# Half-and-half units for the B sweep of a hybrid attention and MLP block on eight cores, with weight halves split four ahead

## Chip, cores and metric

One Trainium2 chip (trn2), eight cores, no communication between them. Each core computes 64 of the 512 tokens (every eighth) and reads all weights and all of x for itself. The metric is the device time of one execution in microseconds (us), taken from the slowest core.

## What is computed

One layer, in float32. The reference, cut to what matters:

```python
h = rmsnorm(x, g_attn)
proj = h @ w_in                      # q, k, v of 6 A heads, 4 B heads, 6 C heads, 128 columns each
out_a = dilated_attention(qa, ka, va, table_a)      # softmax, relative bias
out_b = diff_attention(qb, kb, vb, table_b, lam, lam_init, diff_subln_g)
out_c = stick_breaking_attention(qc, kc, vc)
x = x + concatenate([out_a, out_b, out_c]) @ w_out
h = rmsnorm(x, g_mlp)
x = x + square(relu(h @ w_mlp_in)) @ w_mlp_out
return rmsnorm(x, g_final)
```

x is 512 x 2048, w_in 2048 x 6144, w_out 2048 x 2048, w_mlp_in 2048 x 8192.

## The kernel before

**Two parts instead of one product.** A float32 operand is split into a rounded part ("hi", made by ScalarE, `split` at L527) and the rest ("lo", made by VectorE, `split` at L835). TensorE multiplies hi and lo at full rate and adds the results. Such a split is made for a *half*: 128 x 1024 numbers, half of a *unit* of 128 x 2048 (1 MiB), which is what one DMA loads.

**No keys are made.** The queries of the core are carried through the key weights and then multiplied with x itself. This runs in 48 steps, one for each block of 128 features and each head group in the order B, A, C; the *B sweep* is steps 0 to 15. In step r TensorE does, in this order (loop over STEPS in the tensor block):
- `project_q` for the q-weight halves that the table Q_BEFORE gives to this step, eight matmuls of 512 columns a half pair, so four for a half (only in the B sweep: 24 halves of `wqac` in 16 steps, two in most steps; the 8 halves of `wqb` come before step 0);
- `add_scores(r)`: 12 matmuls of x (hi and lo, a half of x serves two steps) with the carried queries of step r. It waits for `carried_lo(r)`;
- `carry(r + 2)`: the queries times the key tiles of step r + 2. A key tile is 128 x 128 of w_k, used unsplit from its unit; a B step takes 4 tiles, an A or C step 6.

Between them stand ScalarE's `carried_hi(r)` (L534) and VectorE's `carried_lo(r)` (L841), which turn what `carry(r)` left in PSUM into hi and lo.

**The order of the splits** is written by `first_order()`. Before `carried_hi(r)` and `carried_lo(r)` both engines work through all halves up to `BEFORE_CARRIED[r]`; the q-weight halves among them reach to `Q_BEFORE[r - 2] + 2`. `Q_BEFORE[r]` counts the halves that TensorE has multiplied when it reaches `add_scores(r)`, so with steps of two halves these are the halves of step r - 1; those of step r come behind `carried_hi(r)`. A half of x stands behind every odd r, followed by its square (ScalarE L562) and, behind the next split, by the sum of squares (VectorE L856). `w_parts` holds four split weight halves (SPLIT_RING): the split of half n waits until half n - 4 is multiplied. `x_parts` holds two halves of x.

**Loads.** SyncE issues one DMA for each unit, in the order in which `split_order()` first needs them (UNITS, numbers u), into eight slots of `raw` (four more come later). From u = 8 on, `slot_free(u)` waits until the unit that lies in the slot has been used: for a unit with splits until its last `lo` is made, for a unit of key tiles until the last step that reads it has carried (s_c), for x also until it has been squared. In the B sweep x comes as units of two halves, which serve four steps, and the B key tiles as units of 16 tiles, which serve four steps too. `x_own` (1 MiB, the core's own rows twice, `x_dup`) is loaded behind u = 10; ScalarE squares it (L577) beside half number 21. The bias rows (2 x 896 KB) are issued by ScalarE in step 12 (L622).

**After the B sweep** come the A and C sweeps (32 steps without q weights), 32 steps that weigh x by the probabilities and project with w_v, the output projection, and 16 chunks of the MLP, all fed through the same slots.

Of the kernel before, what the change touches and what calls it, by code (L numbers as in the profile page):

```python
# [25 lines left out]
P = 128  # L26
CORES = 8
SEQ = 512
D = 2048
# [3 lines left out]
NK = D // P  # L33
HEADS_A, HEADS_B, HEADS_C = 6, 4, 6
HEADS = HEADS_A + HEADS_B + HEADS_C
# [37 lines left out]
B_HALVES, Q_HALVES = 8, 32  # L73


Q_BEFORE = [B_HALVES + n for n in (0, 2, 3, 5, 6, 8, 10, 12, 14, 16, 18, 20, 22, 24, 24, 24)]
# [3 lines left out]
def tiles_through(step):  # L80

    return HEADS_B * (step + 1) if step < NK else HEADS_B * NK + 6 * (step + 1 - NK)


def q_half(n):

    return ("wqb", n // 2, n % 2) if n < B_HALVES else ("wqac", (n - B_HALVES) // 2, n % 2)


def first_order():  # L90

    order = [q_half(n) for n in range(B_HALVES)]
    before, w, x = [], B_HALVES, 0
    for r in range(NK):
        while r > 1 and w < min(Q_BEFORE[r - 2] + 2, Q_HALVES):
            order.append(q_half(w))
            w += 1
        if r == 2:
            order.append(("xt", 0, 1))
        if r == 0:  # L100
            order.append(("xt", 0, 0))
        before.append(len(order))
        if r > 1 and r % 2:
            order.append(("xt", (r + 1) // 4, (r + 1) // 2 % 2))
    return order, before


def split_order():
# [13 lines left out]
    for kind, i, h in first_order()[0]:  # L122
        if kind == "xt":
            use_x(2 * i + h)
        else:
            use(kind, 2 * i + h)
# [26 lines left out]
    return np.where(dist < half, dist, np.minimum(large, NUM_BUCKETS - 1))  # L153


def build(nc, wqb, wqac, wk, wv, wo, w_up, w_down, x_t, x_k, x_own, x_own_t, g_attn, g_final, bias_in, smalls, out):
    ctx = ExitStack()
    with ctx:
        def sb(name, shape, dtype=F32):
# [2 lines left out]
        def sem(name):  # L162
            return ctx.enter_context(nc.semaphore(name))
# [4 lines left out]

        def unit_of(half):

            return half[0], half[1]

        UNITS = list(dict.fromkeys(unit_of(half) for half in LOAD_ORDER))
        SOURCE = {"wqb": wqb, "wqac": wqac, "wk": wk, "wv": wv, "wo": wo, "up": w_up, "down": w_down,
                  "xt": x_t, "xk": x_k}
        UNIT = {ki: u for u, ki in enumerate(UNITS)}
        POS = {h: n for n, h in enumerate(ORDER)}
# [85 lines left out]
        def raw_half(half):  # L263

            kind, i, h = half
            return raw_of(UNIT[unit_of(half)])[:, 1024 * h:1024 * h + 1024]

        def raw_of(u):
            return raw[:, SLOT[u], :] if SLOT[u] < RAW_RING else extra[SLOT[u] - RAW_RING]
# [19 lines left out]
        s_xsq = sem("x_quarter_squared")  # L289
# [16 lines left out]
        s_c = sem("carried_in_psum")  # L306
# [93 lines left out]
        def width(r):  # L400

            return P * HEADS_B if r < NK else MAPS * NQ
# [22 lines left out]
        def by_query(t):  # L425
            return t.rearrange("p (k q) -> p k q", q=NQ)
# [9 lines left out]
        MLP.append(("down", CHUNKS - 1))  # L436

        FIRST, BEFORE_CARRIED = first_order()

        def splits_before(r):  # L440
# [5 lines left out]
        @block.sync  # L446
        def _(sp):
            sp.dma_start(ga, g_attn).then_inc(s_ga, 16)
            sp.dma_start(x_own_f, x_own_t).then_inc(s_own, 16)

            def slot_free(u):

                old = BEFORE[u]
                if old is not None:
                    kind, i = UNITS[old]
                    if kind == "wk":
                        sp.wait_ge(s_c, 4 * i + 4 if i < 4 else NK + (16 * (i - 4) + 15) // 6 + 1)
                    else:
                        sp.wait_ge(s_lo, SPLIT_OF[old])
                    if kind == "xt" and i < 4:  # L460
                        sp.wait_ge(s_xsq, 2 * i + 2)

            for u, (kind, i) in enumerate(UNITS):

                if u == EXTRA_FIRST[3]:
                    sp.wait_ge(s_kss, 1)
                if u == EXTRA_FIRST[1]:
                    sp.wait_ge(s_el, TILES_B)
                if u == EXTRA_FIRST[2]:
                    sp.wait_ge(s_pl[2], 4)  # L470
                if u == EXTRA_FIRST[0]:
                    sp.wait_ge(s_el, TILES)
                slot_free(u)
                if u == 0:

                    for part in range(2):
                        cols = slice(1024 * part, 1024 * part + 1024)
                        sp.dma_start(raw_of(0)[:, cols], wqb[0][:, cols]).then_inc(s_first[part], 16)
                    continue
                sp.dma_start(raw_of(u), SOURCE[kind][i % 4 if kind in ("xt", "xk") else i])\  # L480
                    .then_inc(s_raw[SLOT[u]], 16)
                if u == 10:
                    sp.dma_start(x_dup[:, :], x_own).then_inc(s_xdup, 16)
                if u == 24:
                    sp.dma_start(given[:, :], smalls).then_inc(s_small, 16)
            slot_free(G_FIN)
            sp.dma_start(g_fin, g_final.rearrange("(o c) -> o c", o=1).to_broadcast([NQ, D])).then_inc(s_gfin, 16)
            for n, g in enumerate((0, 2, 1, 3)):
                sp.wait_ge(s_done[n % 2], n // 2 + 1)
                sp.dma_start(out[:, 512 * g:512 * g + 512], final_rows[:, 512 * g:512 * g + 512]).then_inc(s_out, 16)  # L490
            sp.wait_ge(s_out, 64)
# [332 lines left out]
        def _(dve):  # L824
# [81 lines left out]
            for r in range(STEPS):  # L906
# [4 lines left out]
                s = r - NK  # L911
                if s == -2:
# [1 line left out]
                    dve.wait_ge(s_orstd, 1)  # L914
                    nc.vector.tensor_scalar(q_rows[:, 1024:1536], bank[Q_BANK[1]][:, :], own_rstd, None, ALU.mult)\
                        .then_inc(s_qr[1], 1)
                if s == -1:
                    dve.wait_ge(s_sqsum, 7)
                    nc.vector.tensor_tensor(sq_sum[:, 0:SEQ], sq_sum[:, 0:SEQ], sq_sum[:, SEQ:2 * SEQ], ALU.add)\
                        .then_inc(s_sqsum, 1)  # L920
                    dve.wait_ge(s_qt, 2)
                    nc.vector.tensor_scalar(q_ac[:, 0:6, :], by_query(bank[1][:, 0:384]), 1.0, None, ALU.mult)\
                        .then_inc(s_qa, 1)
# [92 lines left out]
            for n in range(WEIGHS):  # L1016
# [19 lines left out]
                if n in (8, 10):  # L1036
                    i = (n - 8) // 2
# [42 lines left out]
            for b in range(4):  # L1080
                dve.wait_ge(*MULTIPLIED["wo", NK - 4 + b, 1])
                r = x_dup[0:NQ, 512 * b:512 * b + 512]
# [68 lines left out]
        def _(pe):  # L1151
            def mm(o, a, b, start):
                return nc.tensor.matmul(o, a, b, start=start, stop=True, skip_group_check=True)  # L1153

            def ready(kind, i, h):

                pe.wait_ge(s_lo, POS[kind, i, h] + 1)
                return parts_of((kind, i, h))[0]

            def both_parts(o, stationary, w, first, start):  # L1160

                mm(o, stationary, w[:, 0, first:first + 512], start)
                return mm(o, stationary, w[:, 1, first:first + 512], False)
# [7 lines left out]
            def pair(t, k):  # L1171

                return t[:, k, :, :].rearrange("p t q -> p (t q)")
# [31 lines left out]

            def carry(r):

                for u in sorted({UNIT["wk", (tiles_through(r - 1)) // 16], UNIT["wk", (tiles_through(r) - 1) // 16]}):
                    pe.wait_ge(s_raw[SLOT[u]], 16 * LOADS[u])
                if r == 0:  # L1210

                    pe.wait_ge(s_qr[0], 1)
                    pe.wait_ge(s_qb, 1)
                if r >= 2:
                    pe.wait_ge(s_cl, r - 1)
                if r == NK:
                    pe.wait_ge(s_qa, 1)
                if r == 2 * NK:
                    pe.wait_ge(s_qc, 1)
                heads = HEADS_B if r < NK else 6  # L1220
                cols = width(r) // heads
                for h in range(heads):
                    n = tiles_through(r - 1) + h
                    w = raw_of(UNIT["wk", n // 16])[:, P * (n % 16):P * (n % 16) + P]
                    q = q_b[:, h, :] if r < NK else q_ac[:, (0 if r < 2 * NK else 6) + h, :]
                    last = mm(bank[4 + r % 2][:, cols * h:cols * h + cols], w, q, True)
                last.then_inc(s_c, 1)
# [71 lines left out]
            for n in range(B_HALVES):  # L1299
                project_q(n)  # L1300
            turn_q(0)
            carry(0)
            carry(1)
            pe.wait_ge(s_vals, 2)
            for r in range(STEPS):
# [3 lines left out]
                s = r - NK  # L1309
                if s in (-2, -1):  # L1310
                    turn_q(s + 3)
                if s == 1:
# [3 lines left out]
                    for b in range(NB):  # L1316
                        last = mm(bank[6][:, P * b:P * b + P], sq_sum[:, P * b:P * b + P], ones[:, :], True)
# [27 lines left out]
                if r + 2 < STEPS:  # L1345
                    carry(r + 2)
# [79 lines left out]
            for u in range(NK):  # L1426
                if u in (8, NK - 4):
                    pe.wait_ge(s_ml, 3 if u == 8 else 4)
                for h in range(2):
                    w = ready("wo", u, h)  # L1430
                    for i in range(2):
                        k, b = (u, 2 * h + i) if u < NK - 4 else (NK - 4 + 2 * h + i, u - NK + 4)
                        last = both_parts(bank[b][:, :], pair(own, k), w, 512 * i, k == 0)
# [155 lines left out]
```

## Time and profile before

| what | value |
|---|---|
| median of the timed runs | 783.91 us (2 runs: 776.75 and 791.07) |
| the profiled execution's own time | 759.76 us |
| its span, slowest core (core 5) | 758.0 us |
| spans of the eight cores | 750.3 to 758.0 us |
| busy in the span: TensorE, VectorE, ScalarE | 85%, 77%, 68% |
| DMA, mean | 300 GB/s, 227.70 MB |

The profile is of one execution. The span runs from the first to the last instruction on the core; 1.76 us of the execution's time lie outside of it. The granted clock is a share of 2.4 GHz: 1.00 is 2.4 GHz, 0.50 is 1.2 GHz. The DMA share is the mean busy share of the core's 16 DMA engines.

### The profile page before, as it was taken

How to read it: one execution, taken by the hardware profiler on the slowest of the kernel's cores; microseconds unless marked ns; L12 is line 12 of the kernel's file. 1: busy time of each engine (PE TensorE's matmuls, PEld its weight loads, DVE VectorE, ACT ScalarE, POOL GpSimd, SP SyncE). 2: the span in 40 equal slices, each digit the busy share in tenths (PEclk: the TensorE clock that was granted, in tenths of full speed). 3: DMA queues.
4: the chain of work that ended last, by engine and by line, in shares of the span. 5: the costliest groups of instructions: out<-in, count | busy, mean ns of one | idle time of the engine just before them, and what ended most of it. 6: DMA issues, size and time to landing. Idle time of an engine off the chain costs nothing.

```text
span 758.0 us, 9051 instructions; the slowest of 8 cores (750.3 to 758.0 us)
## 1 busy us (share of the span) xinstructions
PE 647.8 (85%) x3362; PEld 499.4 (66%) x3362; DVE 584.3 (77%) x645; ACT 515.2 (68%) x640; POOL 4.9 (1%) x13
## 2 busy tenths in 40 slices
PE   4788899999999999969777999987877777777775
PEld 2577789999989989946565666654444444444442
DVE  3677754766739798879798999988787778778775
ACT  4767544545557787668677999967776666767674
POOL 0000010000000000000000000000000000000000
PEclk9999999999989999998989999999999999999999
DMA  8999899866876788989989999999999999999992
GB/s 260 340 339 334 267 273 324 281 219 219 269 241 214 227 255 282 297 275 299 345 272 334 343 351 342 329 337 345 346 346 329 345 339 348 329 339 349 336 343 52
DMA packets 32683, 227.70 MB, mean 300 GB/s; under 512 B 3728, under 2 KB 3856, under 8 KB 5440
## 3 DMA queue, kind: packets, MB, share of 16 engines
q1 hardware_dynamic: 31648, 225.10, 88.9%
q10 hardware_dynamic: 992, 2.03, 1.1%
q8 instruction: 27, 0.44, 0.2%
q14 instruction: 16, 0.13, 0.1%
HBM read 226.53 MB, written 0.58 MB: 300 GB/s over the span
## 4 chain that ended last, share of the span: by engine, by line
PE 42%; DMA 36%; DVE 11%; ACT 7%; issue 3%; SPq 1%; ACTq 0%; DVEq 0%
PE bank L1153 41%; DMA work<-w_down 18%; DMA raw<-w_up 9%; DVE w_parts L835 7%; DMA raw<-w_down 4%; ACT w_parts L527 4%; DMA raw<-wqac 3%; DMA raw<-wqb 2%; ACT x_parts L527 1%; DVE work L856 1%; ACT work L562 1%; DVE work L1097 0%; DVE x_parts L835 0%; PE bank L1253 0%; DVE carried_ring L1018 0%
## 5 line engine op out<-in xcount | busy, mean ns | idle before, releaser
L835 DVE TENSOR_TENSOR w_parts<-raw,w_parts 128x1024 fp32r<-128x1024 f32 x250 | 296.7, 1221 | 58.9 <-ACT w_parts L527 58.4
L527 ACT ACTIVATE w_parts<-raw 128x1024 fp32r<-128x1024 f32 x250 | 253.6, 1052 | 75.3 <-DMA raw<-w_down 26.6
L1153 PE MATMUL bank<-w_parts,own_stationary 128*128 128x512 f32 x768 | 226.0, 431 | 50.9 <-DVE w_parts L835 50.2
L1153 PEld LDWEIGHTS bank<-w_parts,own_stationary 128*128 128x128 f32 x768 | 138.8, 198 | 131.0 <-DVE w_parts L835 103.2
L1153 PE MATMUL bank<-w_parts,hidden 128*128 128x512 f32 x512 | 146.9, 420 | 30.9 <-DVE w_parts L835 27.7
L1153 PEld LDWEIGHTS bank<-w_parts,hidden 128*128 128x128 f32 x512 | 88.6, 190 | 83.8 <-DVE w_parts L835 69.0
L835 DVE TENSOR_TENSOR w_parts<-work,w_parts 128x1024 fp32r<-128x1024 f32 x102 | 120.6, 1222 | 22.1 <-ACT w_parts L527 21.9
L527 ACT ACTIVATE w_parts<-work 128x1024 fp32r<-128x1024 f32 x102 | 103.9, 1052 | 32.1 <-DMA work<-w_down 15.8
L1153 PE MATMUL bank<-carried_ring,x_parts 128*128 128x384 f32 (+6 forms) x576 | 91.3, 309 | 1.5 <-DVE carried_ring L841 1.5
L1153 PEld LDWEIGHTS bank<-carried_ring,x_parts 128*128 128x128 f32 x576 | 86.3, 194 | 4.8 <-issue 1.6
L534 ACT ACTIVATE carried_ring<-bank,small 128x384 fp32r<-128x384 f32 (+1 forms) x48 | 29.5, 616 | 72.5 <-PE bank L1153 72.4
L841 DVE SCALAR_TENSOR_TENSOR carried_ring<-bank,small,carried_ring 128x384 fp32r<-128x384 f32 (+1 forms) x48 | 31.6, 660 | 49.5 <-ACT carried_ring L534 49.3
L1153 PE MATMUL bank<-probs_hi,x_parts 128*128 128x512 f32 (+3 forms) x256 | 62.4, 317 | 2.7 <-issue 1.6
L1153 PEld LDWEIGHTS bank<-probs_hi,x_parts 128*128 128x128 f32 x256 | 45.5, 189 | 5.9 <-issue 1.9
L1153 PE MATMUL bank<-q_of_a_and_c,raw 128*128 128x64 f32 x352 | 46.0, 282 | 0.0
L835 DVE TENSOR_TENSOR x_parts<-raw,x_parts 128x1024 fp32r<-128x1024 f32 x30 | 36.7, 1223 | 10.3 <-ACT x_parts L527 10.1
L1153 PEld LDWEIGHTS bank<-q_of_a_and_c,raw 128*128 128x128 f32 x352 | 43.3, 198 | 0.0
L1153 PE MATMUL bank<-probs_lo,x_parts 128*128 128x512 f32 (+3 forms) x128 | 41.3, 322 | 0.0
L1153 PE MATMUL bank<-w_parts,carried_ring 128*128 128x256 f32 x256 | 36.8, 287 | 0.7 <-DVE work L991 0.7
L714 ACT ACTIVATE carried_ring<-bank,small 128x512 fp32r<-128x512 f32 x32 | 22.0, 687 | 17.3 <-PE bank L1153 17.3
L1153 PEld LDWEIGHTS bank<-w_parts,carried_ring 128*128 128x128 f32 x256 | 32.3, 189 | 0.8 <-issue 0.8
L527 ACT ACTIVATE x_parts<-raw 128x1024 fp32r<-128x1024 f32 x30 | 31.6, 1052 | 0.0
(157 smaller groups left out, 397.6 us busy)
## 6 DMA issues: line engine op xcount, KB each, us to landing
raw<-w_up SPq DMA_DIRECT2D x43, 1024.0 KB, 32.7
raw<-w_down SPq DMA_DIRECT2D x42, 1024.0 KB, 32.3
work<-w_down SPq DMA_DIRECT2D x22, 1024.0 KB, 32.1
work<-w_up SPq DMA_DIRECT2D x21, 1024.0 KB, 30.9
raw<-wk SPq DMA_DIRECT2D x15, 1024.0 KB, 14.2
raw<-wv SPq DMA_DIRECT2D x13, 1024.0 KB, 6.9
raw<-wqac SPq DMA_DIRECT2D x12, 1024.0 KB, 17.1
raw<-wo SPq DMA_DIRECT2D x11, 1024.0 KB, 8.4
```

The costliest lines, as they stand in the source:

```text
L527: nc.scalar.activation(parts[:, 0, :], raw_half(half), ACT.Copy).then_inc(s_hi, 1)
L534: nc.scalar.activation(carried[:, r % CARRIED_RING, 0, 0:width(r)], bank[4 + r % 2][:, 0:width(r)], ACT.Copy, scale=ga[:, r % NK:r % NK + ...
L562: nc.scalar.activation(sq_new if j else sq_sum, raw_half(ORDER[n]), ACT.Square).then_inc(s_xsq, 1)
L714: nc.scalar.activation(weighted[:, n % Y_RING, :, 0, :], by_query(bank[Y_BANK[n % Y_RING]][:, :]), ACT.Copy, scale=ga[:, n % NK:n % NK + 1 ...
L835: nc.vector.tensor_tensor(parts[:, 1, :], src, parts[:, 0, :].bitcast(F32), ALU.subtract)\
L841: nc.vector.scalar_tensor_tensor(lo, bank[4 + r % 2][:, 0:width(r)], ga[:, r % NK:r % NK + 1], hi.bitcast(F32), ALU.mult, ALU.subtract).th ...
L856: nc.vector.tensor_tensor(sq_sum, sq_sum, sq_new, ALU.add).then_inc(s_sqsum, 1)
L1153: return nc.tensor.matmul(o, a, b, start=start, stop=True, skip_group_check=True)
```

## The change

In the B sweep a unit now holds one half of x (two feature blocks) and the eight key tiles of the same two steps ("xb", eight units instead of four of x and four of key tiles; the bytes are the same). Its slot is free when the half is split, squared and both steps have carried. The q-weight halves are split up to `Q_BEFORE[r - 2] + 4`. The second half of x moves in front of the second pair of weight halves. `x_own` is loaded behind u = 12. The last addition of squares now falls into step 16, so the fold of the two halves of the sum (L919 before) moves from step 15 to step 16 behind `carried_lo(16)`. The host lays the arrays out to match.

```diff
     for r in range(NK):
-        while r > 1 and w < min(Q_BEFORE[r - 2] + 2, Q_HALVES):
+        while r > 1 and w < min(Q_BEFORE[r - 2] + 4, Q_HALVES):
+            if w == B_HALVES + 2:
+                order.append(("xt", 0, 1))
             order.append(q_half(w))
             w += 1
-        if r == 2:
-            order.append(("xt", 0, 1))
...
         def unit_of(half):
-            return half[0], half[1]
+            kind, i, h = half
+            return ("xb", 2 * i + h) if kind in ("xt", "wk") and i < 4 else (kind, i)
...
+        def key_tile(n):
+            if n < HEADS_B * NK:
+                return UNIT["xb", n // 8], 1024 + P * (n % 8)
+            return UNIT["wk", n // 16], P * (n % 16)
...
                     if kind == "wk":
-                        sp.wait_ge(s_c, 4 * i + 4 if i < 4 else NK + (16 * (i - 4) + 15) // 6 + 1)
+                        sp.wait_ge(s_c, NK + (16 * (i - 4) + 15) // 6 + 1)
                     else:
                         sp.wait_ge(s_lo, SPLIT_OF[old])
-                    if kind == "xt" and i < 4:
-                        sp.wait_ge(s_xsq, 2 * i + 2)
+                    if kind == "xb":
+                        sp.wait_ge(s_c, 2 * i + 2)
+                        sp.wait_ge(s_xsq, i + 1)
...
-                if u == 10:
+                if u == 12:
                     sp.dma_start(x_dup[:, :], x_own).then_inc(s_xdup, 16)
...
-                if s == -1:
+                if s == 0:
                     dve.wait_ge(s_sqsum, 7)
...
-                for u in sorted({UNIT["wk", (tiles_through(r - 1)) // 16], UNIT["wk", (tiles_through(r) - 1) // 16]}):
+                for u in sorted({key_tile(n)[0] for n in (tiles_through(r - 1), tiles_through(r) - 1)}):
                     pe.wait_ge(s_raw[SLOT[u]], 16 * LOADS[u])
```

ScalarE at the start of the B sweep. `carried_ring<-bank` is `carried_hi` (the x2 is of steps 0 and 1, the next of step 2, and so on), `w_parts<-raw` a split of a q-weight half, `x_parts<-raw` one of x, `work<-raw` the square of that x. Before:

```order
L534 ACTIVATE carried_ring<-bank,small 128x512 x2
L527 ACTIVATE w_parts<-raw 128x1024 x2
L527 ACTIVATE x_parts<-raw 128x1024
L562 ACTIVATE work<-raw 128x1024
L534 ACTIVATE carried_ring<-bank,small 128x512
L527 ACTIVATE w_parts<-raw 128x1024 x2
L534 ACTIVATE carried_ring<-bank,small 128x512
L527 ACTIVATE x_parts<-raw 128x1024
L562 ACTIVATE work<-raw 128x1024
L527 ACTIVATE w_parts<-raw 128x1024
L534 ACTIVATE carried_ring<-bank,small 128x512
```

The same place now (the lines are numbered 9 higher in the changed file):

```order
L543 ACTIVATE carried_ring<-bank,small 128x512 x2
L536 ACTIVATE w_parts<-raw 128x1024 x2
L536 ACTIVATE x_parts<-raw 128x1024
L571 ACTIVATE work<-raw 128x1024
L536 ACTIVATE w_parts<-raw 128x1024 x2
L543 ACTIVATE carried_ring<-bank,small 128x512
L536 ACTIVATE w_parts<-raw 128x1024 x2
L543 ACTIVATE carried_ring<-bank,small 128x512
L536 ACTIVATE x_parts<-raw 128x1024
L571 ACTIVATE work<-raw 128x1024
L536 ACTIVATE w_parts<-raw 128x1024
L543 ACTIVATE carried_ring<-bank,small 128x512
```

Before, `carried_hi(2)` has two weight splits in front of it and `carried_hi(3)` four; now four and six. Every later carried step has the weight halves of two more places in front of it, until none are left.

VectorE around the end of the B sweep. `carried_ring<-bank,small,carried_ring` is `carried_lo` (128x512 in the B sweep, 128x384 from step 16), L856 (now L865) adds a square to the sum, L919 (now L928) folds the sum. Before, from the last x half of the B sweep to step 16:

```order
L835 TENSOR_TENSOR x_parts<-raw,x_parts 128x1024
L835 TENSOR_TENSOR w_parts<-raw,w_parts 128x1024
L856 TENSOR_TENSOR work<-work 128x1024
L835 TENSOR_TENSOR w_parts<-raw,w_parts 128x1024
L841 SCALAR_TENSOR_TENSOR carried_ring<-bank,small,carried_ring 128x512
L915 TENSOR_SCALAR work<-bank,small 128x512
L841 SCALAR_TENSOR_TENSOR carried_ring<-bank,small,carried_ring 128x512
L919 TENSOR_TENSOR work<-work 128x512
L922 TENSOR_SCALAR q_of_a_and_c<-bank 128x384
L835 TENSOR_TENSOR x_parts<-raw,x_parts 128x1024
L841 SCALAR_TENSOR_TENSOR carried_ring<-bank,small,carried_ring 128x384 x2
```

Now:

```order
L844 TENSOR_TENSOR w_parts<-raw,w_parts 128x1024 x2
L850 SCALAR_TENSOR_TENSOR carried_ring<-bank,small,carried_ring 128x512
L844 TENSOR_TENSOR x_parts<-raw,x_parts 128x1024
L850 SCALAR_TENSOR_TENSOR carried_ring<-bank,small,carried_ring 128x512
L924 TENSOR_SCALAR work<-bank,small 128x512
L850 SCALAR_TENSOR_TENSOR carried_ring<-bank,small,carried_ring 128x512
L932 TENSOR_SCALAR q_of_a_and_c<-bank 128x384
L844 TENSOR_TENSOR x_parts<-raw,x_parts 128x1024
L865 TENSOR_TENSOR work<-work 128x1024
L850 SCALAR_TENSOR_TENSOR carried_ring<-bank,small,carried_ring 128x384
L928 TENSOR_TENSOR work<-work 128x512
L850 SCALAR_TENSOR_TENSOR carried_ring<-bank,small,carried_ring 128x384
```

The last two weight splits have moved in front of the last x half, the last addition stands behind the first x split of the A sweep, in front of `carried_lo(16)`, and the fold behind it. TensorE's own order of matmuls is unchanged; only the slots that it waits for differ.

## Rows read from the trace of the kernel before

**Rows 1.** Span and mean granted clock of two of the cores.

```profile
core 3: 755.7 us, clock 0.976
...
core 5: 758.0 us, clock 0.975
```

**Rows 2.** Windows by stage, core 5: busy PE, PEld, DVE, ACT, POOL; clock, DMA share, GB/s.

```profile
32.00:113.00 81.00, 73.30 (x448) 64.21 (x448) 58.33 (x59) 51.12 (x63) 2.93 (x1) 1.00 0.94 307
113.00:217.00 104.00, 103.39 (x818) 103.26 (x817) 62.74 (x115) 50.69 (x88) 0.15 (x1) 0.95 0.81 264
...
410.00:730.00 320.00, 264.94 (x998) 165.23 (x998) 268.08 (x251) 239.96 (x264) 0.00 (x0) 0.99 1.00 341
```

**Rows 3.** Timeline of TensorE: start, length, matmuls [idle before, who ended it].

```profile
78.83 2.02 PE L1153 MATMUL bank<-carried_ring,x_parts 128*128 128x512 f32 x12
...
81.55 2.09 PE L1153 MATMUL bank<-w_parts,own_stationary 128*128 128x512 f32 x8
83.49 2.02 PE L1153 MATMUL bank<-carried_ring,x_parts 128*128 128x512 f32 x12
...
86.68 1.20 PE L1153 MATMUL bank<-w_parts,own_stationary 128*128 128x512 f32 x4 [0.23 <-DVE w_parts L835]
88.95 1.21 PE L1153 MATMUL bank<-w_parts,own_stationary 128*128 128x512 f32 x4 [1.07 <-DVE w_parts L835]
90.00 2.03 PE L1153 MATMUL bank<-carried_ring,x_parts 128*128 128x512 f32 x12
...
113.07 1.77 PE L1153 MATMUL bank<-carried_ring,x_parts 128*128 128x384 f32 x12
```

**Rows 4.** Waits between 32 and 113 us: engine, line, who released it: us, times, longest.

```profile
PE bank L1153 <- DVE w_parts L835: 7.7, 10, 1.1
...
ACT w_parts L527 <- DMA raw<-wqac: 4.7, 3, 3.8
```

**Rows 5.** Timeline of ScalarE (ACT) and VectorE (DVE), one step with x.

```profile
82.42 1.05 ACT L527 ACTIVATE x_parts<-raw 128x1024 fp32r<-128x1024 f32 x1
...
84.32 1.99 ACT L527 ACTIVATE w_parts<-raw 128x1024 fp32r<-128x1024 f32 x2
...
85.40 1.23 DVE L835 TENSOR_TENSOR w_parts<-raw,w_parts 128x1024 fp32r<-128x1024 f32 x1 [0.67 <-ACT w_parts L527]
...
86.54 1.22 DVE L856 TENSOR_TENSOR work<-work 128x1024 f32<-128x1024 f32 x1
...
87.67 1.22 DVE L835 TENSOR_TENSOR w_parts<-raw,w_parts 128x1024 fp32r<-128x1024 f32 x1
...
88.81 0.74 DVE L841 SCALAR_TENSOR_TENSOR carried_ring<-bank,small,carried_ring 128x512 fp32r<-128x512 f32 x1
```

**Rows 6.** Three of the loads, each with its issue time and time to landing.

```profile
L480 SPq DMA_DIRECT2D raw<-x_t x1: 327/327/327, 18.4 to 18.4; - x1
...
DMA to landing us min/median/max: 21.7/21.7/21.7
...
L480 SPq DMA_DIRECT2D raw<-wqac x1: 328/328/328, 66.6 to 66.6; - x1
...
DMA to landing us min/median/max: 14.3/14.3/14.3
...
L480 SPq DMA_DIRECT2D raw<-x_t x1: 484/484/484, 84.5 to 84.5; - x1
...
DMA to landing us min/median/max: 15.2/15.2/15.2
```

**Rows 7.** Windows: the B sweep's loads, the dip, the bias rows, a throttled stretch.

```profile
36.00:80.00 44.00, 38.91 (x226) 33.38 (x226) 34.92 (x36) 30.81 (x39) 0.00 (x0) 1.00 1.00 338
80.00:84.00 4.00, 4.00 (x27) 3.56 (x26) 1.92 (x3) 2.16 (x3) 0.00 (x0) 1.00 0.36 123
...
88.00:118.00 30.00, 27.75 (x192) 25.68 (x192) 17.24 (x23) 13.26 (x17) 3.09 (x1) 1.00 0.94 275
...
208.00:212.00 4.00, 4.00 (x20) 4.00 (x20) 1.46 (x3) 1.28 (x3) 0.00 (x0) 0.50 1.01 350
```

More of the change, by code:

```diff
@@ L153, in bucket_of_distance, with build @@
     return np.where(dist < half, dist, np.minimum(large, NUM_BUCKETS - 1))
-def build(nc, wqb, wqac, wk, wv, wo, w_up, w_down, x_t, x_k, x_own, x_own_t, g_attn, g_final, bias_in, smalls, out):
+def build(nc, wqb, wqac, xb, wk, wv, wo, w_up, w_down, x_t, x_k, x_own, x_own_t, g_attn, g_final, bias_in, smalls, out):
     ctx = ExitStack()
@@ L169, in unit_of @@
         def unit_of(half):
-            return half[0], half[1]
+            kind, i, h = half
+            return ("xb", 2 * i + h) if kind in ("xt", "wk") and i < 4 else (kind, i)
         UNITS = list(dict.fromkeys(unit_of(half) for half in LOAD_ORDER))
-        SOURCE = {"wqb": wqb, "wqac": wqac, "wk": wk, "wv": wv, "wo": wo, "up": w_up, "down": w_down,
+        SOURCE = {"wqb": wqb, "wqac": wqac, "xb": xb, "wk": wk, "wv": wv, "wo": wo, "up": w_up, "down": w_down,
                   "xt": x_t, "xk": x_k}
@@ L265, in raw_half @@
             kind, i, h = half
-            return raw_of(UNIT[unit_of(half)])[:, 1024 * h:1024 * h + 1024]
+            part = h if unit_of(half)[0] != "xb" else 0 if kind == "xt" else 1
+            return raw_of(UNIT[unit_of(half)])[:, 1024 * part:1024 * part + 1024]
+        def key_tile(n):
+            if n < HEADS_B * NK:
+                return UNIT["xb", n // 8], 1024 + P * (n % 8)
+            return UNIT["wk", n // 16], P * (n % 16)
         def raw_of(u):
@@ L479, in _ @@
                     continue
-                sp.dma_start(raw_of(u), SOURCE[kind][i % 4 if kind in ("xt", "xk") else i])\
+                sp.dma_start(raw_of(u), SOURCE[kind][i % 4 if kind in ("xt", "xk") else i - 4 if kind == "wk" else i])\
                     .then_inc(s_raw[SLOT[u]], 16)
-                if u == 10:
+                if u == 12:
                     sp.dma_start(x_dup[:, :], x_own).then_inc(s_xdup, 16)
@@ L920, in _ @@
                         .then_inc(s_sqsum, 1)
+                if s == -1:
                     dve.wait_ge(s_qt, 2)
@@ L1222, in carry @@
                 for h in range(heads):
-                    n = tiles_through(r - 1) + h
-                    w = raw_of(UNIT["wk", n // 16])[:, P * (n % 16):P * (n % 16) + P]
+                    u, first = key_tile(tiles_through(r - 1) + h)
+                    w = raw_of(u)[:, first:first + P]
                     q = q_b[:, h, :] if r < NK else q_ac[:, (0 if r < 2 * NK else 6) + h, :]
@@ L1536 @@
                     .reshape(12, P, D)),
-        "wk": lay(np.concatenate([k_tiles[:, :, first:last].transpose(0, 2, 3, 1).reshape(-1, P, P)
-                                  for first, last in ((HEADS_A, HEADS_A + HEADS_B), (0, HEADS_A),
-                                                      (HEADS_A + HEADS_B, HEADS))])
-                  .reshape(16, 16, P, P).transpose(0, 2, 1, 3).reshape(16, P, D)),
+        "xb": lay(np.concatenate([x.reshape(SEQ, 8, 2, P).transpose(1, 3, 2, 0).reshape(8, P, 1024),
+                                  k_tiles[:, :, HEADS_A:HEADS_A + HEADS_B].transpose(0, 2, 3, 1).reshape(8, 8, P, P)
+                                  .transpose(0, 2, 1, 3).reshape(8, P, 1024)], axis=2)),
+        "wk": lay(np.concatenate([k_tiles[:, :, :HEADS_A], k_tiles[:, :, HEADS_A + HEADS_B:]])
+                  .transpose(0, 2, 3, 1).reshape(12, 16, P, P).transpose(0, 2, 1, 3).reshape(12, P, D)),
         "wv": lay(w_v.reshape(8, 2, P, 2, 1024).transpose(3, 0, 2, 1, 4).reshape(16, P, D)),
```

## The prediction

> **What bounds the kernel now.** I read the spans of the cores first: core 5 is the slowest, 758.0 us [rows 1]. Then the windows by stage [rows 2]. From 410 us on the DMA engines are busy all the time (share 1.00, 341 GB/s) and the stage lasts as long as its bytes take. From 113 to 217 us, the A and C sweeps, TensorE is busy for 103.39 of 104 us and the DMA share is 0.81. The B sweep, which the change touches, is neither: 73.30 of 81 us on TensorE, a DMA share of 0.94. Third, the waits of that window [rows 4]: TensorE stood still 7.7 us in 10 waits, all for VectorE's split of a q-weight half. Fourth, the timelines of one pair of steps. On TensorE the scores of step 9 start at 78.83, the matmuls of the next two weight halves at 81.55, the scores of step 10 at 83.49, those of step 11 at 90.00 [rows 3]. Scores and the next carry take 81.55 - 78.83 = 2.72 us, two weight halves 83.49 - 81.55 = 1.94, a step 4.66, a pair 9.32. The pair took 90.00 - 78.83 = 11.17, so 1.85 were lost, of which 0.23 + 1.07 = 1.30 are idle time and 0.55, 0.27 for each wait, a slower restart. The reason stands on the other engines [rows 5]: behind `carried_hi` ScalarE makes x and its square (82.42 to 84.32) and only then the two weight halves; VectorE follows with split, sum of squares, split (85.40, 86.54, 87.67), and TensorE starts the second half at 88.95, when the last of them is made. TensorE, ScalarE and VectorE run in a circle here, each waiting for work that could have been done a step earlier.
>
> **What the split four ahead removes.** The halves of step r + 1 now stand in front of `carried_hi(r)`. They need only slots of the split ring whose halves were multiplied before the scores of step r - 2, so ScalarE can make them while TensorE still works on step r - 2 and r - 1. The circle is cut. All 10 waits are of this kind: 7.7 + 10 x 0.27 = 10.4 us; I take 10.3, since the shorter waits also restart a little faster. TensorE's own pace then sets the sweep if the others keep up. ScalarE per pair: x and square 1.90, four weight halves 4 x 1.00, two `carried_hi` at about 0.7, together 7.3 of 9.32. VectorE: x 1.23, sum 1.22, four halves 4 x 1.22, two `carried_lo` at 0.74, together 8.8 of 9.32 [rows 5]. That is tight but under TensorE's pace, and the splits have a step in hand.
>
> **What it adds.** Splits that stand in front of `carried_hi(r)` also hold it up. In step 2 four instead of two weight splits come first: ScalarE gets to `carried_hi(2)` 2.0 us later, VectorE too; there TensorE is just ahead, and I count 0.1 us. From then on the place costs nothing unless a unit of weights lands late: then ScalarE waits with `carried_hi(r)` behind it, VectorE with `carried_lo(r)`, and TensorE with the scores of step r. From the landing of the unit it takes, as in rows 5, 88.81 + 0.74 - 84.32 = 5.23, say 5.3 us, to the scores of a step with x.
>
> **Loads.** The bytes are the same and the engines were already busy: 338 GB/s at share 1.00 from 36 to 80 us [rows 7]. Unit 9 landed at 18.4 + 21.7 = 40.1, unit 21 at 66.6 + 14.3 = 80.9 [rows 6]; between them lie 13 transfers (12 units and the own rows), 3.14 us each. Three units serve a pair of steps: 9.42 us against TensorE's 9.32. So the loads are as close as VectorE. Position by position: unit 15 (weights of step 8) lands at 40.1 + 7 x 3.14 = 62.1, which allows the scores of step 8 at 67.4; unit 21 (weights of step 12) lands at 80.9 and allows those of step 12 at 86.2. TensorE without stalls reaches step 12 at about 86.2 as well: before, it stood there 8.5 us later, with 8 of the 10 waits behind it. Cost: 0, with no reserve. If a transfer took the 3.8 us that 275 GB/s give [rows 7], the 13 would cost 13 x 0.66 = 8.6 us; at the pace of the row, nothing. I take the row of the same stretch.
>
> The finer units make this possible. A slot with a pair of steps is free after two steps instead of four, so unit 23 is issued after the splits of step 8 and not at 81.8. The dip between 80 and 84 us (share 0.36, 123 GB/s [rows 7]) goes, 2.5 us of transfer are won ahead of the A sweep. Moving the own rows two units back brings units 11 and 12, of which the second carries the keys of step 6, 3.1 us forward; ScalarE's square of them (some 2 us for a tile twice as wide as rows 5's) now stands ahead of `carried_hi(6)`, with that step's reserve of about 2 us to hide in. Without this cover it costs up to 2 us.
>
> **The end of the sweep.** The bias rows (1.83 MB) are issued in step 12. While they run, the engines moved 275 GB/s [rows 7]. The x of the A sweep is unit 25: it landed at 84.5 + 15.2 = 99.7 before [rows 6]. Now at most four units stand between 80.9 and it: 4 x 3.14 gives 93.5, and 4.19 + 1.83 MB at 275 GB/s 102.8. I take 99.8, between the ends and as before. Behind it stand ScalarE's 1.05, VectorE's split 1.23, the sum 1.22 (the one that the change puts ahead of `carried_lo(16)`) and 0.7: step 16 can start at 104.0. TensorE alone would be there at 113.07 - 10.3 = 102.8. Loss 1.2, with ends of 0 and 4.2. The fold of the sum moves behind `carried_lo(16)`; it is needed one step later, under TensorE's matmuls: 0.
>
> The Trainium skill ("DMA: Bandwidth & Descriptors", Queues, rings and completion order) says that each DMA engine takes turns between the queues that have work. By that rule the loads would get half the rate while the bias rows last, some 11 us at 338 GB/s, and unit 25 would land near 99; an estimate beside my 99.8. Its "HBM Reference" (Specifications) gives about 358 GB/s to a core whose neighbour streams too. By it a transfer would take 2.93 us and the loads would have 0.2 x 13 = 2.7 us in hand at step 12; the row of this kernel, 338 GB/s with all cores loading, speaks against it.
>
> **Sum.** 10.3 - 0.1 - 0 - 1.2 = 9.0 us at the start of the A sweep. What follows is the same program on the same bytes. Up to 410 us the DMA share is below 1 [rows 2], and loads are issued as slots come free, so the transfers move with TensorE; the full stretch begins 9 us earlier and ends 9 us earlier. The profiled execution took 759.76 us, the median of the runs shown is 783.91, 24.2 more; the program is the same, so I carry the shift over unchanged. 759.76 - 9.0 = 750.8; on the median 783.91 - 9.0 = 774.9.
>
> **Rivals.**
> - *The loads bind the sweep.* If a transfer takes 3.5 us (300 GB/s), 13 x 0.36 = 4.7 us of the gain go: 4.3 us, 779.6. For it: 9.42 against 9.32 per pair, and VectorE at 8.8. Against: the row with 338 GB/s.
> - *More than forecast.* Core 5 spent 10 us at the lower clock (0.50, the 1.2 GHz level) in the middle of the C sweep, right behind unbroken work [rows 7], and that costs it about 5 us; core 3 ended at 755.7 [rows 1]. If no core has such a stretch on its path, 2 to 5 us more go: gain 13, 771. Beyond 2% it comes only if the median of new runs also lies nearer to the profiled execution.
> - *The gain is taken back.* The sweep is shorter, but the saturated end does not start earlier since the loads of the middle stages do not follow: 783.9. Against: a share of 0.81 [rows 2] leaves them room. The same number if the splits do not run ahead after all, because something else keeps ScalarE.
> - *Slower: the weight splits block `carried_hi`.* With the eight cores now asking without the pause at 80 us, the rate could fall further than the rows show, say to 4.9 us a transfer (215 GB/s). Each late unit then holds `carried_hi` and with it the scores: 13 x 1.76 = 22.9 us against 9.0 won, 797.8. The point from which it decides is 275 GB/s (3.8 us a unit), where the 9 us are used up. For it: the bias rows show that rate at the end of the sweep. Against: 338 GB/s over 44 us.
>
> **How the numbers follow.** Forecast 0.52, loads bind 0.16, more 0.16, taken back 0.08, slower 0.08. The measurement can tell about 2%, 15.7 us. Of "more" a half and of nothing else comes beyond that on the fast side: 0.08; of "slower" 0.06 beyond it; 0.86 within. The range: the sum's own bounds are gains of 10.3 and 4; the rivals reach from 13 to 0. On the profiled execution that is 747 to 760, on the median 771 to 784. The runs shown lie between 759.76 and 791.07, so the median of new ones can lie at either; I let the range reach from 747, the profiled execution with the larger gain, to 786, two above no change.
>
> **What would show it.** Right: the waits of TensorE for q-weight splits in the B sweep fall from 7.7 us to under 1.5; a pair of steps takes 9.3 to 9.5 us; step 16 starts at 103 to 105 us; SyncE's loads show no dip near 80 us; the rest of the timeline is the old one shifted. The loads bind: `carried_hi` is late behind ScalarE's waits for `raw<-wqac`, more than the 4.7 us of before [rows 4]. Wrong: step 16 later than 109 us, or step 16 early and the last transfer not.

## Result and profile after

The changed kernel takes 755.81 us in the median of 11 runs (751.07 to 775.51), the kernel before 767.85 in the median of the 10 runs beside it. The ratio is 0.9855 with a 95% interval of 0.9815 to 0.9895: 11.1 us less, between 8.1 and 14.2. The profiled execution took 754.97 us, 4.8 less than that of before. Executions in which the cores of one die stood at a lower clock for a long stretch are left out of the ratio but pull both medians up, and the two cores in such a stretch are left out of the stage times given for e3 and e11.

The spans of cores 4 to 7 and the window views of the slowest core, 7 (busy PE, PEld, DVE, ACT, POOL; clock, DMA share, GB/s), answer to [rows 1, 2]:

```profile
core 4: 742.7 us, clock 0.982
core 5: 750.4 us, clock 0.972
core 6: 738.8 us, clock 0.977
core 7: 753.2 us, clock 0.972
```

```profile
32.00:103.00 71.00, 70.34 (x441) 63.41 (x441) 57.24 (x59) 52.36 (x64) 2.22 (x1) 1.00 1.00 322
103.00:207.00 104.00, 103.26 (x810) 102.99 (x809) 63.23 (x116) 50.53 (x87) 0.87 (x1) 0.94 0.85 281
...
310.00:340.00 30.00, 24.01 (x118) 17.48 (x116) 24.12 (x27) 21.71 (x29) 0.00 (x0) 1.00 0.74 253
340.00:400.00 60.00, 48.72 (x194) 35.59 (x193) 52.70 (x56) 44.23 (x55) 0.00 (x0) 0.89 0.95 321
400.00:720.00 320.00, 264.82 (x1010) 165.50 (x1009) 269.70 (x252) 240.70 (x265) 0.00 (x0) 1.00 1.00 342
```

In the B sweep TensorE is busy for 70.34 of 71 us and the DMA share is 1.00. The saturated end begins some ten us earlier: the last ten us with a low DMA share are 380 to 390 before (core 5) and 370 to 380 now (core 7).

```profile
380.00:390.00 10.00, 6.81 (x18) 5.36 (x19) 9.35 (x9) 5.43 (x7) 0.00 (x0) 0.66 0.68 233
...
370.00:380.00 10.00, 5.85 (x19) 4.36 (x18) 9.59 (x11) 6.22 (x10) 0.00 (x0) 0.83 0.73 278
```

TensorE's timeline in the B sweep, the same pair of steps as [rows 3] and the two places of interest beside it:

```profile
41.49 2.14 PE L1163 MATMUL bank<-carried_ring,x_parts 128*128 128x512 f32 x12 [0.66 <-DVE carried_ring L850]
...
77.91 2.02 PE L1163 MATMUL bank<-carried_ring,x_parts 128*128 128x512 f32 x12
...
80.63 2.09 PE L1163 MATMUL bank<-w_parts,own_stationary 128*128 128x512 f32 x8
82.56 2.02 PE L1163 MATMUL bank<-carried_ring,x_parts 128*128 128x512 f32 x12
...
87.22 2.02 PE L1163 MATMUL bank<-carried_ring,x_parts 128*128 128x512 f32 x12
...
103.78 1.77 PE L1163 MATMUL bank<-carried_ring,x_parts 128*128 128x384 f32 x12
```

A pair takes 87.22 - 77.91 = 9.31 us instead of 11.17, and the two weight halves are one unbroken group. Step 16 starts at 103.78 (before: 113.07 on core 5, 113.29 on core 7). The waits between 32 and 103 us, beside [rows 4]:

```profile
ACT w_parts L536 <- DMA raw<-wqac: 4.1, 6, 1.2
...
ACT x_parts L536 <- DMA raw<-x_t: 3.4, 1, 3.4
...
PE bank L1163 <- DVE carried_ring L850: 0.7, 1, 0.7
```

On core 7 TensorE has one wait left, 0.66 us for `carried_lo(2)`. Cores 0 and 1 have it too, cores 4 and 6 wait 0.30 and 0.27 there and the other three hardly at all; at step 16 core 1 waits 0.45 and core 3 0.60 for `carried_lo(16)`. ScalarE waits for loads six times for weights and once for the x of the A sweep, but in front of work that is not yet due. That x (unit 25) and the windows that answer to [rows 6, 7]:

```profile
L489 SPq DMA_DIRECT2D raw<-x_t x1: 328/328/328, 76.3 to 76.3; - x1
...
DMA to landing us min/median/max: 22.6/22.6/22.6
```

```profile
60.00:80.00 20.00, 20.00 (x124) 18.11 (x123) 17.56 (x18) 15.30 (x17) 0.00 (x0) 1.00 0.99 346
80.00:84.00 4.00, 4.00 (x24) 3.53 (x24) 2.84 (x4) 3.70 (x5) 0.00 (x0) 1.00 0.98 346
88.00:110.00 22.00, 22.00 (x170) 21.27 (x168) 10.74 (x18) 6.94 (x11) 3.09 (x1) 1.00 0.99 277
196.00:200.00 4.00, 4.00 (x18) 4.00 (x18) 0.46 (x1) 0.00 (x0) 0.00 (x0) 0.50 1.01 338
```

The dip near 80 us is gone, unit 25 lands at 76.3 + 22.6 = 98.9, and the bias rows press the rate to 277 GB/s as before. The last row is a place of the C sweep at the lower clock (0.50, the 1.2 GHz level).

**Where the time went, core by core.** From the starts of the matmuls in the timelines of all eight cores I took four places: the first scores (step 0), the scores of step 16, the first weighing of x, the first matmul of w_down. The mean over the eight cores, in us:

| kernel | to step 0 | step 0 to 16 (B) | 16 to weighing (A, C) | to w_down | w_down to end | span |
|---|---|---|---|---|---|---|
| before | 32.1 | 81.0 | 103.7 | 181.1 | 356.2 | 754.2 |
| changed | 32.4 | 71.7 | 105.5 | 180.7 | 356.8 | 747.2 |
| e1, split order only | 32.8 | 76.8 | 107.6 | 180.9 | 358.0 | 756.1 |
| e2, units only | 32.5 | 79.2 | 103.7 | 180.8 | 357.3 | 753.5 |
| e4, delay before 16 | 31.9 | 80.8 | 107.3 | 180.9 | 356.2 | 757.1 |
| e5, 1 MiB more | 32.3 | 77.7 | 105.8 | 180.9 | 355.0 | 751.6 |
| e7, two ahead in step 2 | 32.3 | 71.8 | 109.0 | 180.6 | 358.6 | 752.5 |
| e8, four late slots | 32.3 | 72.1 | 105.3 | 180.5 | 348.4 | 738.7 |
| e9, two late slots | 32.0 | 72.3 | 104.6 | 180.9 | 350.2 | 740.0 |
| e10, before with late slots | 32.2 | 81.3 | 106.1 | 181.0 | 347.3 | 747.9 |

The B sweep is 9.3 us shorter (on the cores of the changed kernel it takes 71.0 to 72.5); as step 0 comes 0.3 later, step 16 comes 9.0 earlier. The A and C sweeps are either about 102.5 us or longer by what a stretch at the lower clock costs: 4.8 us where it lasted 10.2 us (cores 4 and 5 before), 7.4 where it lasted 17.1 (cores 0, 5 and 7 after). Between the cores without such a stretch in the C sweep the span fell from 753.0 to 744.1, by 8.8. Cores 2 and 3 of the profile after stood at a granted clock of 0.81 for 154 us of the MLP; without them it is 743.1, 9.9 less.

### The profile page after: what moved, and what is told of

Same layout as the page of the kernel before. It is cut to its first block, busy times and chain, and to the rows that moved or that the text cites. A ratio compares the mean times of both kernels' runs of the same rounds, so it can differ in the third digit from the quotient of the medians.

```text
span 753.2 us, 9055 instructions; the slowest of 8 cores (738.8 to 753.2 us)
## 1 busy us (share of the span) xinstructions
PE 650.5 (86%) x3362; PEld 501.7 (67%) x3362; DVE 583.0 (77%) x645; ACT 516.2 (69%) x640; POOL 4.9 (1%) x13
## 4 chain that ended last, share of the span: by engine, by line
DMA 41%; PE 40%; DVE 11%; ACT 5%; issue 2%; SPq 0%; ACTq 0%; DVEq 0%
PE bank L1163 40%; DMA work<-w_down 18%; DMA raw<-w_up 12%; DVE w_parts L844 7%; DMA raw<-w_down 4%; DMA raw<-x_t 4%; ACT w_parts L536 3%; DMA raw<-wqb 2%; DVE x_parts L844 1%; ACT x_parts L536 1%; DVE work L1107 0%; PE bank L1263 0%; DVE carried_ring L1028 0%; DVE x_own_rows L1093 0%; DVE hidden L1117 0%
## 5 line engine op out<-in xcount | busy, mean ns | idle before, releaser
L1163 PE MATMUL bank<-w_parts,own_stationary 128*128 128x512 f32 x768 | 221.5, 423 | 44.5 <-DVE w_parts L844 44.0
L1163 PEld LDWEIGHTS bank<-w_parts,own_stationary 128*128 128x128 f32 x768 | 134.9, 193 | 123.5 <-DVE w_parts L844 96.9
L1163 PE MATMUL bank<-carried_ring,x_parts 128*128 128x384 f32 (+6 forms) x576 | 93.4, 314 | 0.8 <-DVE carried_ring L850 0.7
L1163 PEld LDWEIGHTS bank<-carried_ring,x_parts 128*128 128x128 f32 x576 | 88.3, 198 | 4.7 <-DVE carried_ring L850 1.4
L1163 PEld LDWEIGHTS bank<-w_parts,carried_ring 128*128 128x128 f32 x256 | 32.3, 189 | 0.8 <-issue 0.8
## 6 DMA issues: line engine op xcount, KB each, us to landing
raw<-w_up SPq DMA_DIRECT2D x43, 1024.0 KB, 32.3
work<-w_down SPq DMA_DIRECT2D x22, 1024.0 KB, 31.9
work<-w_up SPq DMA_DIRECT2D x21, 1024.0 KB, 32.4
```

## Experiments

**e1, the split order alone.** The old units with the new `first_order()` and the fold in step 16:

```diff
-        while r > 1 and w < min(Q_BEFORE[r - 2] + 2, Q_HALVES):
+        while r > 1 and w < min(Q_BEFORE[r - 2] + 4, Q_HALVES):
+            if w == B_HALVES + 2:
+                order.append(("xt", 0, 1))
...
-        if r == 2:
-            order.append(("xt", 0, 1))
```

> The split order of the change with the old units (x and key tiles apart, own rows behind u = 10). Theory (the split order cuts the circle, the units only let the loads keep up): TensorE's waits for q-weight splits nearly vanish, but the weight units stand one place later in the load order than in the change, so that carried_hi waits behind them: from step 0 to step 16 74 us (before 81.0, changed kernel 71.7, mean over the cores), about 7 of the 9.3 us; time 0.988 to 0.992 of before. Rival (the finer units make the gain): 79 us or more.

Measured: 76.8 us, ratio 0.9941 (0.9913 to 0.9968), between theory and rival. Its core 0, waits and timeline:

```profile
ACT w_parts L527 <- DMA raw<-wqac: 4.4, 2, 4.0
...
PE bank L1154 <- DVE carried_ring L841: 4.2, 2, 3.5
```

```profile
53.36 3.78 PE L1154 MATMUL bank<-carried_ring,x_parts 128*128 128x512 f32 x12 [3.52 <-DVE carried_ring L841]
```

The waits for weight splits are gone, as expected, and one wait of 3.52 us for `carried_lo(4)` has come (2.0 to 4.1 us on the eight cores): ScalarE stands at a weight unit that has not landed (4.0 us) with `carried_hi(4)` behind it. What I had not priced is what follows: the same 12 matmuls take 3.78 us instead of 2.02, at the lower clock. So 4.2 of the 9.3 us, not 7. This is the blocking of which the slower rival spoke, at a small size.

**e2, the units alone.** The new units with the old `first_order()`, own rows behind u = 10.

> The finer units with the old split order (two halves ahead, own rows behind u = 10). Theory: the circle of ScalarE, VectorE and TensorE stays, 80.5 to 81.5 us from step 0 to step 16, ten waits of TensorE for q-weight splits with about 7.7 us, ratio to before 1.00. Rival (finer units make the gain): 77 us or less.

Measured: 79.2 us, ratio 0.9984 (0.9954 to 1.0015), again between theory and rival. Core 0, the waits and two of the rows that repeat:

```profile
PE bank L1162 <- DVE w_parts L844: 5.6, 10, 1.1
```

```profile
74.28 1.20 PE L1162 MATMUL bank<-w_parts,own_stationary 128*128 128x512 f32 x4 [0.23 <-DVE w_parts L844]
76.55 1.19 PE L1162 MATMUL bank<-w_parts,own_stationary 128*128 128x512 f32 x4 [1.07 <-DVE w_parts L844]
```

The circle stays, but its first turns are shorter: no wait of ScalarE for weights is left (4.7 us before, [rows 4]). So I put the 1.8 us down to late weights and not to the circle. Both parts together give 9.3, alone 4.2 and 1.8: each needs the other.

**e3, the own rows behind u = 10 again.**

```diff
-                if u == 12:
+                if u == 10:
```

> The changed kernel with the own rows loaded behind u = 10 again. Theory (units 11 and 12 land 3.1 us later, 12 carries the keys of step 6 and had a small reserve): 0.3 to 1.5 us more from step 0 to step 16 than the 71.7 of the changed kernel. Rival (the loads have room there): under 0.3 us.

Cores 0 to 5 take 71.8 to 72.1 us, 72.0 in the mean: 0.27 more than the changed kernel. That is on the border between theory and rival and less than the 1.6 us by which the cores of the changed kernel differ, so the cost isn't shown. The late keys are: on cores 0, 2 and 5 TensorE waits 0.6 to 1.0 us since the keys of step 6 have not landed, and those three have no wait in step 2. Core 0:

```profile
51.75 1.16 PE L1163 MATMUL bank<-q_of_b,raw 128*128 128x128 f32 x8 [1.00 <-DMA raw<-xb]
```

**e4, a delay of known size.** The 6 matmuls that carry step 16 are made eight times.

```diff
-                for h in range(heads):
+                for h in [*range(heads)] * (8 if r == NK else 1):
```

> The changed kernel; the 6 matmuls that carry step 16 are made 8 times (the same result, 7 x 1.3 = 9.1 us more on TensorE at the start of the A sweep). Theory (what follows the B sweep moves as a whole, and the saturated end starts when the middle lets it): the spans of cores without a stretch at the lower clock in the C sweep are 8 to 9.5 us longer than in the changed kernel, the time is that of the kernel before within 2 us. Rival (the saturated end takes back a part): less than 5 us longer.

The delay shows whole, 80.8 - 71.7 = 9.1 us, and the stages behind it are as long as before: to w_down 180.9, to the end 356.2. The ratio is 0.9987 (0.9955 to 1.0019). The two cores without a stretch at the lower clock in the C sweep have a mean span of 752.4, 8.2 above those of the changed kernel. So 8.2 of the 9.1 us come through there, and the rival, less than 5, falls.

**e5, one more load.** 1 MiB more in two halves behind u = 13, into columns that nobody reads; the bias rows and the clearing of the scores wait for it.

```diff
+                if u == 13:
+                    for first in (2048, 5632):
+                        sp.dma_start(work[:, first:first + 1024], w_down[0][:, 0:1024]).then_inc(s_more, 16)
```

> The changed kernel with 1 MiB more behind u = 13, into columns nobody reads. Theory of the prediction (the loads are as close as VectorE, no reserve at steps 8 and 12): step 16 starts 2.5 to 3.1 us later after step 0, 74.2 to 74.8 us. Rival (the loads have a reserve, the sweep runs at TensorE's pace): under 0.7 us later, 72.4 or less.

Measured 77.7, 6.0 us more, twice what the theory allowed. Core 0:

```profile
65.02 2.08 PE L1169 MATMUL bank<-q_of_b,raw 128*128 128x128 f32 x8 [4.75 <-DMA raw<-xb]
```

```profile
32.00:60.00 28.00, 27.96 (x171) 24.98 (x171) 25.28 (x25) 23.28 (x30) 0.00 (x0) 1.00 1.01 308
60.00:80.00 20.00, 15.25 (x77) 13.35 (x77) 11.99 (x13) 11.83 (x14) 0.00 (x0) 0.83 1.00 344
```

There is no reserve, as I held. But one transfer costs twice its length: the rate was 308 GB/s instead of 338 while it ran (0.84 MB less in 28 us, 2.5 us of transfer), TensorE waits 4.75 us for the keys of step 8 and not for a split (3.0 to 4.2 on the other cores), and behind the wait it runs at the lower clock for a while (0.83 in the mean of the window). On five of the cores TensorE also waits 0.7 to 1.5 us for `carried_lo(16)`.

**e7, two halves ahead in step 2.**

```diff
-        while r > 1 and w < min(Q_BEFORE[r - 2] + 4, Q_HALVES):
-            if w == B_HALVES + 2:
-                order.append(("xt", 0, 1))
+        while r > 1 and w < min(Q_BEFORE[r - 2] + (2 if r == 2 else 4), Q_HALVES):
...
+        if r == 2:
+            order.append(("xt", 0, 1))
```

> The changed kernel, but only two halves ahead in front of carried_hi(2), four from step 3. Theory (the 0.66 us that TensorE waits for carried_lo(2), with its restart, is the price of the two splits moved in front of it): no wait there, from step 0 to step 16 70.9 us instead of 71.7; time within 1 us of the changed kernel. Rival (the sweep pays for it elsewhere, as the splits then come late in step 3): 71.7 or more.

The wait in step 2 is gone, and the sweep is no shorter: 71.8 in the mean, 71.0 to 72.8. The profiled execution took 756.68 us, 1.7 more than that of the changed kernel. Core 4:

```profile
104.73 1.79 PE L1163 MATMUL bank<-carried_ring,x_parts 128*128 128x384 f32 x12 [0.93 <-DVE carried_ring L850]
```

On cores 0 and 4 TensorE now comes to step 16 before its x, and waits 0.9 us; on cores 1 and 7 it waits 0.1 us or less, on the other four not at all. My theory for the front was right, and on cores 0 and 4 the loads take the gain at the other end. That doesn't account for the whole mean: on cores 3 and 5 step 0 takes 6.7 us instead of 4.7 to 5.2, at the lower clock, and core 2 loses 0.9 behind a weight split in step 8. Cores 6 and 7 take 71.0. Its profile has a stretch at the lower clock in the C sweep on all eight cores (109.0).

**e11, e7 with the bias rows four steps later.**

```diff
-                if s == -4:
+                if s == 0:
```

> e7_two_ahead_in_step_2 with the bias rows issued behind carried_hi(16) instead of carried_hi(12). Theory (without a wait in step 2 TensorE comes to step 16 before its x, whose load shares the engines with the bias rows): the wait of 0.9 us for carried_lo(16) goes, 70.9 to 71.1 us from step 0 to step 16; the bias rows then land in time for step 24 or hold it up by up to 3 us. Rival (the x of the A sweep is late for other reasons): the wait stays, 71.7.

Of six cores, four take 70.6 to 71.0 us, TensorE's own pace, two 71.6 and 72.6; none waits at step 16. The x of step 16 on core 0 here, and on core 4 of e7:

```profile
L489 SPq DMA_DIRECT2D raw<-x_t x1: 328/328/328, 75.0 to 75.0; - x1
...
DMA to landing us min/median/max: 17.7/17.7/17.7
...
L489 SPq DMA_DIRECT2D raw<-x_t x1: 328/328/328, 76.1 to 76.1; - x1
...
DMA to landing us min/median/max: 24.5/24.5/24.5
```

It lands at 92.7 instead of 100.6. So the bias rows on the same DMA engines are what makes that x late. The price comes later and is higher than I expected, on core 0:

```profile
134.82 1.12 PE L1263 MATMUL bank<-ident,work 128*128 128x128 f32 x4 [4.09 <-DVE work L876]
136.25 3.20 PE L1163 MATMUL bank<-carried_ring,x_parts 128*128 128x384 f32 x12 [0.32 <-DVE carried_ring L850]
```

TensorE waits 4.1 us for the logits that need the bias, then runs at the lower clock (3.20 us for 12 matmuls that take 1.77), and the A and C sweeps take 111 us and more. Step 12 is the better place.

**e8 and e9, slots for the end.** e4 says that the end starts when the middle lets it, and between 310 and 340 us the DMA share is only 0.74. The x parts and the probabilities are not used once the last x has been weighed, so their room takes four (e8) or two (e9) more units from u = 80 on:

```diff
-RAW_RING, EXTRA = 8, 4
+RAW_RING, EXTRA = 8, 8
...
+        early = ExitStack()
+        x_parts = early.enter_context(nc.sbuf_tensor("x_parts", [P, 2, 2, 1024], F32R))
+        p_hi = early.enter_context(nc.sbuf_tensor("probs_hi", [P, PASSES * PASS_COLS], F32R))
+        p_lo = early.enter_context(nc.sbuf_tensor("probs_lo", [P, PASSES * PASS_COLS], F32R))
+        early.close()
+        late = sb("late_slots", [P, 4, 2048])
...
+        EXTRA_FIRST = {3: UNIT["wk", 4] + 8, 1: UNIT["wk", 4] + 21, 0: UNIT["wk", 4] + 30, 2: UNIT["wk", 4] + 44, 4: 80, 5: 81, 6: 82, 7: 83}
...
+                if u == EXTRA_FIRST[4]:
+                    sp.wait_ge(s_y, WEIGHS)
```

> The changed kernel with four more slots once the last x has been weighed (step n = 31, 312 us): units 80 to 83 and their successors lie where x_parts and the probabilities were. Theory (from there the saturated end begins when slots let it; the DMA engines are idle for 10.9 us between 310 and 400 us): 7 to 10 us less, ratio to before 0.972 to 0.977. Rival (the end runs at VectorE's pace, or the loads of the end are not what it waits for): under 3 us less, 0.981 or more.

> As e8_four_late_slots with two more slots (x_parts only). Theory: two units of 3.07 us each go forward, the stretch from the first down matmul to the end is 5 to 6.1 us shorter than in the changed kernel (356.5); with four slots 8 to 10. Rival: both the same, under 3.

e8: 745.78 us, ratio 0.9742 (0.9692 to 0.9791). From the first w_down matmul to the end 348.4 us, 8.4 less than in the changed kernel; e9 350.2, 6.6 less, a little more than the 6.1 of two transfers (its profiled execution took 744.37 us). In e8 the third and fourth slot give only 1.8 more: from 310 to 400 us the DMA share is 0.97 in e9 (core 2) and 1.00 in e8 (core 3), so there is little idle time left for them to fill. The windows of e8, core 4:

```profile
310.00:320.00 10.00, 8.36 (x54) 7.20 (x53) 7.87 (x12) 7.71 (x12) 0.00 (x0) 1.00 0.96 333
320.00:330.00 10.00, 8.78 (x43) 6.34 (x43) 7.50 (x8) 5.14 (x8) 0.00 (x0) 1.00 1.01 342
330.00:340.00 10.00, 7.03 (x20) 5.45 (x19) 8.24 (x9) 6.91 (x9) 0.00 (x0) 0.66 1.00 351
```

```profile
370.00:400.00 30.00, 22.37 (x81) 16.42 (x80) 26.80 (x28) 20.70 (x27) 0.00 (x0) 0.84 0.99 340
```

**e10, the kernel before with the late slots.** The edit of e8 in the kernel before.

> The kernel before with the four late slots alone. Theory (the two changes act at separate places, each shifts what follows): from step 0 to step 16 81.0 as before, from the first down matmul to the end 348 to 349 instead of 356.2; ratio to before 0.987 to 0.991, and this ratio times that of the change (0.9855) is about that of both together (0.9742). Rival (the late slots only serve a kernel that comes early to the MLP): under 3 us, 0.996 or more.

The B sweep takes 81.3 as before, the end 347.3, 8.9 less, where in the changed kernel the late slots gave 8.4. By the stages the two changes are independent within 0.5 us. The timed runs don't settle the ratio: 756.90 to 772.19 us in four runs against 761.96 to 795.43 of before.

## Why the prediction was right in its mechanism and wrong in its time

- **The bound of the B sweep** was the circle of ScalarE, VectorE and TensorE, and the change cuts it: a pair of steps takes 9.31 us where 9.32 was worked out, the waits for weight splits are gone, step 16 starts at 103.78 and the dip near 80 us is gone, as was said. But "all 10 waits are of this kind" holds only in part: in e2, without late weights, the ten waits come to 5.6 us instead of 7.7 and the sweep is 1.8 shorter. The 10.3 us as a whole was right: 81.0 - 10.3 = 70.7, and e11 has cores at 70.6 to 71.0.
- **Cost in front of `carried_hi(2)`**: priced at 0.1, on core 7 it is 0.66 idle plus a slower restart, 0.9, and 0.6 in the mean of the cores. The term was sized from TensorE's start alone; four splits on VectorE and the x split between them add up. e7 removes it.
- **The x of step 16**: priced at 1.2, it cost TensorE nothing on core 7, where the load landed at 98.9 (99.8 was said), and 0.2 in the mean of the cores. TensorE came there 1.0 later than assumed, so the chain of 4.2 us ended in time. The errors of these two terms, 0.5 too little and 1.0 too much, pull opposite ways, so that it is in part luck that their sum came out so close; e7 and e11 show that they hang together by the lead of TensorE over that load.
- **The loads have no reserve** but bind nothing: right at the size of the change, wrong in the price of a miss. I let a late transfer cost its own length; e5 measures 6.0 us for 3.1, and e1 is 5.1 us behind the changed kernel with one wait of 2.0 to 4.1.
- **The gain passes through to the end**: e4 shows it with 9.1 us in and 8.2 out on the cores that can be compared.
- **The size.** 9.0 us were forecast at step 16 and 9.0 were measured: 9.3 won in the sweep and 0.3 lost ahead of it. Of the time itself 11.1 went (8.1 to 14.2); whether more than the sweep's 9.3 is in it stays open. The profiled execution gained only 4.8, in part since its slowest cores had a longer stretch at the lower clock than those of before (110.2 against 107.4 in the A and C sweeps); my "more" rival had only thought of its absence.
- **The step that failed** is the base of the sum. The words "the program is the same, so I carry the shift over unchanged" took the 24.2 us between the profiled execution and the median of two as a property of the program and gave 774.9 on the median. Its only reason, that the program is the same, doesn't hold for a number that scatters from one execution to the next. Eight further executions of the kernel before took 761.09 to 776.35 us, with a median of 765.3, and the changed kernel's median of 755.81 lies 0.8 above its profiled execution, not 24.2. So the forecast was 19.1 us too high and the range for the median, 771 to 784, missed; that 755.81 lies within 747 to 786 comes from its spanning both bases, and not from knowing which would hold.
- **What a measurement can tell** failed as well. I had put it at about 2% and 0.86 on "within 2%", as if that were nearly the same as no change. The interval is 0.4% to either side, so the gain of 1.1% to 1.9% lies within 2% and is yet clear of no change.

## What to carry to other kernels

Where a helper engine makes work in the order in which it is asked, look at what stands in front of the short step that the bound engine waits for, and make the long work one turn earlier; then see whether its loads come one turn earlier too, or the short step waits behind them. Mark a few places on the bound engine of every core and compare stretch by stretch: one profile showed the 4 and 2 us of e1 and e2, where the time scatters by several us; the 0.3 us of e3 is below what it can tell. A saturated end begins when the middle and the last slots let it: here memory that was free by then, used as slots, gave 8.4 us, nearly as much as the faster middle.

## What the runs showed of the hardware

- A stretch of 10.2 or 17.1 us at the lower clock fell into the C sweep, behind unbroken matmuls, on two of eight cores before, three after, six in e1, one in e2, five in e4, three in e5, all eight in e7, three in e8. It costs 4.8 or 7.4 us, and in the profiles before and after the slowest cores have it. It was not found what brings it on; none of the edits aims at it.
- TensorE ran at the lower clock right behind waits of 2.0 to 4.1 us (e1, all cores), 3.0 to 4.75 (e5) and 3.8 to 5.0 (e11). In e1 the step behind the wait took 6.1 to 6.3 us instead of 4.65 on seven cores, 7.4 on core 0: such a wait costs some 1.5 to 2.7 us on top of itself. Most waits of about 1 us had no such effect, but the length of one wait doesn't decide it alone. On core 3 of the kernel before the clock fell behind waits of 0.48 and 1.07 us, and the scores of step 7 took 2.99 us instead of 2.02:

```profile
64.26 1.20 PE L1153 MATMUL bank<-w_parts,own_stationary 128*128 128x512 f32 x4 [0.48 <-DVE w_parts L835]
66.53 1.83 PE L1153 MATMUL bank<-w_parts,own_stationary 128*128 128x512 f32 x4 [1.07 <-DVE w_parts L835]
68.16 2.99 PE L1153 MATMUL bank<-carried_ring,x_parts 128*128 128x512 f32 x12
```

- The rate of the loads fell from 346 to 277 GB/s while the bias rows ran on ScalarE's queue, at a DMA share of 0.99.
